# A hybrid decoder layer on eight cores: work handed between VectorE, ScalarE and GpSimd, and stage joints reordered

## The chip, the cores and the metric

The kernel runs on all 8 cores of one Trainium2 chip. Each core computes 2048 tokens of one sequence with no exchange between cores. The metric is the device time of the slowest core in microseconds (us), as the median of several runs.

## What is computed

One layer of a decoder trunk, batch 2, 8192 tokens, model width 1024:

```
hn = RMSNorm(x);  [q|k|v|u] = hn @ W_in + b_in          # 512 + 128 + 128 + 512 columns
attention: 8 query heads, 2 key heads, window 128, partial rotary, learned sinks
    m = max(max(s), sink);  p = exp(s - m);  o = (p / (sum p + exp(sink - m))) @ v
state space: 32 groups of 16 channels, 64 complex states;  y = gelu(ssm(u));  ssm = y * sigmoid(y @ w_glu + b_glu)
h = x + concat(RMSNorm(attn), RMSNorm(ssm)) @ W_out
up = conv3(RMSNorm(h) @ w_up) + conv_b                   # 2 x 2816 channels, causal, 3 taps per channel
h = h + (silu(gate) * val) @ w_down;  out = RMSNorm(h)
```

A core needs the states that earlier tokens leave behind, so it also projects u for the 6144 tokens before its own (zeroed by flags where there are none).

## The kernel before

Each engine has one hand-written program (`pe`, `act`, `dve`, `pool`, and `sp` for most DMAs). Engines wait for each other by counting semaphores: `up(name, event)` raises one at an instruction's end, `at(name, event)` is the value to wait for, `end(name)` its last. Each engine executes strictly in its written order. The work falls into stages, and the `PH_...` lists name the semaphores that every engine waits for at a stage's end.

**Rows, projections and attention (`PH_A`).** 64 tiles of 128 rows; a generator `order()` makes one list of steps, `PLAN`, that all engines walk through, each doing its part of a step. Tile t: SP loads 128x1024 rows into one of three buffers (`xload`); ScalarE squares them and forms the reciprocal root (`square`); VectorE scales them to bf16 (`norm`, L993); TensorE turns them by eight transposes (`turn`, L518); ScalarE copies the turned rows out of PSUM (`turned`, L797); TensorE projects them to u (`project_u`, L529) and, for the window's tiles, to q, k, v (L562); VectorE adds the bias (`u_out`, L1002). From tile `NA` = 40 on, 17 attention blocks run beside the remaining tiles, one a step, spread over five steps each: `scores` (TensorE, L573, L576), `maxima` (VectorE: row maxima L1041, their negative L1044, sink minus maximum `esk` L1048), `expo` (ScalarE, eight exponentials that also sum, L804), `turn_p` and the copies of the turned probabilities (L585, L1188), `denominators` (VectorE: sum L1052, reciprocal L1054), `values` (TensorE, L594), `heads` (VectorE: scaling L1061, sum of squares L1064), the norm of the attention rows (ScalarE L846, L848; VectorE `attb` L1178), their turn and copy (L602, L851). In twelve of these steps GpSimd and VectorE also build state-space matrices (`weight`: L1166 on VectorE, L1417 and L1422 on GpSimd). Transposes of all kinds share two PSUM banks in turn (`tp_bank`); from tile 40 on u has one bank. In the list before, an attention step has, for every engine, u of the tile before, the scores, then the turn of the next tile; the same order, u before the turn, holds for the last steps without scores.

**State space (`PH_P`, `PH_C`).** After the constants cs1, cs2 have been loaded, VectorE builds output matrices (L1223 to L1234). Then four rounds k of four steps q of two groups: earlier states are summed (`earlier`), TensorE makes input products (`inputs`, L645, L649), VectorE rotates them (L1261, L1265), scans, rotates back (L1284, L1285), TensorE makes output products (`outputs`, L662 to L664), VectorE adds the skip term (L1291), ScalarE applies the Gelu (L892). SP writes y to DRAM and reads it back with channels on partitions; `by_tokens` casts it (L1471, L1473). Weights of the next stage are loaded by the same queue through three buffers and cast by ScalarE (`gate_weights`).

**Gating and output projection (`PH_D`).** 20 blocks (5 token chunks by 4 channel tiles): product (`glu`, L700), sigmoid (L909), product with y (`gated`, VectorE, L1320), bf16 copy (GpSimd, L1436), square (ScalarE, L916), sum over channels by a product with ones in fp32 (`square_sum`, L709). Then 17 row tiles: output projection (`oproj`, L727), residual (L1344, L1346), norm (L1354), turn (L736), copy (L940).

**Feed-forward (`PH_E`).** 22 channel tiles by 5 token chunks of 410 are 110 tiles k. Each has a gate and a value half in one of eight PSUM banks, eight products each (L759); ScalarE evacuates with bias and the last tap (L958), VectorE adds two taps to each half (L1371), ScalarE applies SiLU (L963), GpSimd multiplies gate and value (L1460) and casts the weights of the next channel tile (L1444, L1448).

**Heads (the last stage).** 16 row tiles by two halves, 22 products each (L769); VectorE adds the residual (L1388) and applies the last norm (L1392).

The lines that set the order of the taps and of the gating sums before:

```python
            for i in range(2):
                e.scalar_tensor_tensor(a, ps[(2 * k + gv) % 8][:, 1 - i:n + 1 - i], cw3[:, ch, 1 - i:2 - i], a, ALU.mult, ALU.add).then_inc(*up("tap", (k, gv, i)))
                e.wait_ge(*at("tap", (k, gv, i)))
```

## Time and profile before

| | |
|---|---|
| Median of 3 runs | 1319.82 us (1318.36 to 1334.47) |
| Profiled execution | 1321.35 us, span 1319.8 us on its slowest core (all cores 1312.3 to 1319.8) |
| Busy | TensorE 1008.6 us, VectorE 910.8, ScalarE 659.4, GpSimd 326.5 |
| Stages | rows and attention to 446, state space to 672, gating to 711, output projection to 797, feed-forward 806 to 1151, heads 1159 to 1313 |

The profile is one execution, recorded on the slowest core. In its rows PE is TensorE's products, PEld its weight loads, DVE VectorE, ACT ScalarE, POOL GpSimd, SPq SP's DMA queue; L12 is a line of the kernel. A row of the order of time gives start and duration in us, the operation with its output and inputs, how many (x8), and in brackets how long the engine sat idle before it and what ended that.

### The profile page before, as it was taken

How to read it: one execution, taken by the hardware profiler on the slowest of the kernel's cores; microseconds unless marked ns; L12 is line 12 of the kernel's file. 1: busy time of each engine (PE TensorE's matmuls, PEld its weight loads, DVE VectorE, ACT ScalarE, POOL GpSimd, SP SyncE). 2: the span in 40 equal slices, each digit the busy share in tenths (PEclk: the TensorE clock that was granted, in tenths of full speed). 3: DMA queues.
4: the chain of work that ended last, by engine and by line, in shares of the span. 5: the costliest groups of instructions: out<-in, count | busy, mean ns of one | idle time of the engine just before them, and what ended most of it. 6: DMA issues, size and time to landing. Idle time of an engine off the chain costs nothing.

```text
span 1319.8 us, 20771 instructions; the slowest of 8 cores (1312.3 to 1319.8 us)
## 1 busy us (share of the span) xinstructions
PE 1008.6 (76%) x6004; PEld 504.9 (38%) x6004; DVE 910.8 (69%) x1427; ACT 659.4 (50%) x1318; POOL 326.5 (25%) x251
## 2 busy tenths in 40 slices
PE   3689999777787422323159986999999999789997
PEld 1355554344444211211013443554444444334443
DVE  3565789789887489788444994888888888822322
ACT  4686342677688445542453554655555555511111
POOL 1414454333300100000011002455545554400000
PEclk9999999689799856556579997999999999989999
DMA  8954232111112032034530653222222223132322
GB/s 244 280 166 120 78 97 76 48 49 49 49 57 73 17 50 54 11 64 112 148 93 1 239 208 129 111 97 97 96 97 96 96 103 115 40 112 96 124 100 96
DMA packets 46415, 131.65 MB, mean 100 GB/s; under 512 B 13832, under 2 KB 18312, under 8 KB 43088
## 3 DMA queue, kind: packets, MB, share of 16 engines
q1 hardware_dynamic: 45568, 127.96, 31.0%
q0 software_dynamic: 736, 2.36, 0.6%
q8 instruction: 51, 0.84, 0.3%
q14 instruction: 60, 0.49, 0.1%
HBM read 107.67 MB, written 20.99 MB: 97 GB/s over the span
## 4 chain that ended last, share of the span: by engine, by line
PE 37%; DVE 37%; issue 12%; DMA 6%; ACT 6%; DVEq 2%; SPq 1%; POOL 0%; ACTq 0%; POOLq 0%
PE psum L769 12%; DVE accg L1371 10%; DVE accv L1371 10%; PE psum L562 6%; PE psum L529 5%; DMA xt<-xw 3%; PE psum L727 3%; DVE mx L1041 2%; PE psum L759 2%; ACT pbf L804 1%; DMA gs<-Zp 1%; ACT hnb L783 1%; DVE hnb L993 1%; ACT hnT L797 1%; PE psum L518 1%
## 5 line engine op out<-in xcount | busy, mean ns | idle before, releaser
L759 PE MATMUL psum<-hn2T,wub 128*128 128x412 bf16 (+1 forms) x1760 | 336.4, 338 | 13.6 <-POOL wub L1444 9.7
L759 PEld LDWEIGHTS psum<-hn2T,wub 128*128 128x128 bf16 x1760 | 160.4, 97 | 189.5 <-issue 82.3
L1371 DVE SCALAR_TENSOR_TENSOR accg<-psum,cw_s,accg 128x410 f32<-128x410 f32 (+1 forms) x220 | 141.8, 645 | 46.3 <-DVE accv L1371 18.0
L1371 DVE SCALAR_TENSOR_TENSOR accv<-psum,cw_s,accv 128x410 f32<-128x410 f32 (+1 forms) x220 | 141.8, 645 | 32.6 <-DVE accg L1371 19.2
L769 PE MATMUL psum<-wdb,actT 128*128 128x512 bf16 x704 | 154.0, 382 | 12.6 <-POOL actT L1460 12.6
L1460 POOL TENSOR_TENSOR actT<-accg,accv 128x410 bf16<-128x410 f32 (+1 forms) x110 | 116.1, 1056 | 170.9 <-DVE accv L1371 163.7
L529 PE MATMUL psum<-winu,hnT 128*128 128x512 bf16 x512 | 131.1, 402 | 21.3 <-ACT hnT L797 19.6
L963 ACT ACTIVATE accg<-accg 128x410 f32<-128x410 f32 (+1 forms) x110 | 60.0, 545 | 146.2 <-DVE accg L1371 146.0
L769 PEld LDWEIGHTS psum<-wdb,actT 128*128 128x128 bf16 x704 | 69.3, 99 | 97.3 <-issue 15.5
L797 ACT ACTIVATE hnT<-psum 128x1024 bf16<-128x1024 bf16 x64 | 65.3, 1020 | 80.2 <-PE psum L518 80.2
L783 ACT ACTIVATE hnb<-xt 128x1024 bf16<-128x1024 f32 x64 | 68.1, 1064 | 35.9 <-DMA xt<-xw 35.8
L562 PE MATMUL psum<-hnT,winq 128*128 128x512 bf16 (+2 forms) x440 | 85.8, 350 | 0.0
L976 ACT ACTIVATE osq<-ob 128x1024 bf16<-128x1024 f32 x16 | 16.9, 1056 | 133.0 <-DVE ob L1388 133.0
L958 ACT ACTIVATE accg<-psum,cb_s,cw_s 128x410 f32<-128x410 f32 (+1 forms) x110 | 74.6, 678 | 13.4 <-PE psum L759 13.4
L1002 DVE SCALAR_TENSOR_TENSOR ub<-bub_s,flags_s,psum 128x512 bf16<-128x512 f32 x64 | 47.5, 743 | 47.9 <-PE psum L529 47.7
L958 ACT ACTIVATE accv<-psum,cb_s,cw_s 128x410 f32<-128x410 f32 (+1 forms) x110 | 75.2, 684 | 8.4 <-PE psum L759 8.3
L1388 DVE TENSOR_TENSOR ob<-psum,hr 128x512 f32<-128x512 f32 x32 | 22.1, 692 | 83.0 <-PE psum L769 83.0
L529 PEld LDWEIGHTS psum<-winu,hnT 128*128 128x128 bf16 x512 | 49.6, 103 | 75.8 <-issue 35.4
L1436 POOL CAST mixS<-gs 128x408 bf16<-128x408 f32 (+1 forms) x20 | 11.1, 555 | 247.2 <-DVE gs L1320 247.2
L662 PE MATMUL psum<-P,CL 128*128 128x257 bf16 x32 | 12.0, 374 | 75.4 <-DVE P L1285 75.4
L804 ACT ACTIVATE pbf<-psum,negm 128x256 bf16<-128x256 f32 x136 | 62.3, 487 | 12.8 <-DVE negm L1044 12.8
L993 DVE TENSOR_SCALAR hnb<-xt,sst 128x1024 bf16<-128x1024 f32 x64 | 58.6, 916 | 11.5 <-ACT sst L787 8.0
(223 smaller groups left out, 1644.3 us busy)
## 6 DMA issues: line engine op xcount, KB each, us to landing
xt<-xw SPq DMA_DIRECT2D x64, 512.0 KB, 3.7
wus<-wup SPq DMA_DIRECT2D x22, 1024.0 KB, 5.8
wds<-wdown SPq DMA_DIRECT2D x22, 512.0 KB, 3.6
xr<-xo SPq DMA_DIRECT2D x16, 512.0 KB, 3.8
hs<-xr SPq DMA_DIRECT2D x16, 512.0 KB, 2.6
hr<-hs SPq DMA_DIRECT2D x16, 512.0 KB, 4.0
out<-ob SPq DMA_DIRECT2D x16, 512.0 KB, 2.9
wst<-win SPq DMA_DIRECT2D x15, 512.0 KB, 8.3
```

The costliest lines, as they stand in the source:

```text
L529: ins = e.matmul(ps[u_bank(t)], h[:, dc, t % 8, :], winu[:, dc, :], start=(dc == 0), stop=(dc == 7))
L562: ins = e.matmul(o[:, 0:num], winq[:, dc, ch * 128:(ch + 1) * 128], cols(hn, dc), start=(dc == 0), stop=(dc == 7))
L759: ins = e.matmul(ps[(2 * k + gv) % 8][:, 0:n + 2], wub[fc % 2][:, dc, gv * 128:(gv + 1) * 128], hn2T[:, dc, t0:t0 + n + 2], start=(dc == 0 ...
L769: ins = e.matmul(ps[(n % 2) * 2 + hf], actT[:, f, n * 128:(n + 1) * 128], wdb[:, f, hf * 512:(hf + 1) * 512], start=(f == 0), stop=(f == N ...
L783: e.activation(hnb[s], xt[s], AF.Square, scale=1.0 / 32, accum_out=sst[s][:, 0:1]).then_inc(*up("sq", t))
L797: e.activation(hnT[h_buf(s)][:, :, t % 8, :], psb[4 + k % 2].rearrange("p (c t) -> p c t", c=8), AF.Copy).then_inc(*up("hnT", t))
L804: e.activation(pbf[n % 2][:, h, :], ps[h // 2][:, h % 2 * 256:h % 2 * 256 + 256], AF.Exp, bias=negm[:, h:h + 1], scale=0.125, accum_out=rs ...
L958: e.activation(acc[k % 3][:, 0:n], ps[(2 * k + gv) % 8][:, 2:n + 2], AF.Identity, bias=cb[:, ch:ch + 1], scale=cw3[:, ch, 2:3]).then_inc(* ...
L963: e.activation(a, a, AF.Silu).then_inc(*up("silu", k))
L993: e.tensor_scalar(hnb[s], xt[s], sst[s][:, 1:2], None, ALU.mult).then_inc(*up("hn", t))
L1371: e.scalar_tensor_tensor(a, ps[(2 * k + gv) % 8][:, 1 - i:n + 1 - i], cw3[:, ch, 1 - i:2 - i], a, ALU.mult, ALU.add).then_inc(*up("tap", ( ...
L1460: e.tensor_tensor(actT[:, fc, t0:t0 + n], accg[k % 3][:, 0:n], accv[k % 3][:, 0:n], ALU.mult).then_inc(*up("act_out", k))
```

## The change

It does not alter what is computed. Its parts:

1. **Attention steps.** From tile 41 on the norm of the rows moves from VectorE to GpSimd (`hn_p`); from tile 40 on the copy of the turned rows moves from ScalarE to VectorE (`hnT_v`). Three small operations move from VectorE to GpSimd: `esk` (sink minus maximum), `den` (the denominators' sum), `att_hn` (scaling of the attention rows). VectorE's `heads` goes behind the copies of the probabilities. In attention steps the scores go behind the turn of the tile; after the last attention step the turn of a tile goes ahead of the u product of the one before.
2. **State space.** cs1 and cs2 are loaded at tile 56. `inputs` runs two steps ahead of `outputs`, `earlier_inputs` of the next round one step sooner. The order of the gate weights' loads and casts changes (six loads ahead of the last rows); the last cast is split by columns, half on ScalarE and half on VectorE, in place of 96 and 32 partitions. A small sigmoid at the stage's end has its function table loaded there.
3. **Gating.** Four square buffers; GpSimd adds each pair of squares, TensorE sums ten pairs in place of 20 blocks. The first feed-forward weights have buffers of their own, are loaded at the end of the state-space stage and cast behind the last gating copy.
4. **Feed-forward and heads.** The first tile's products go ahead of the last two row turns; the feed-forward then waits for three semaphores in place of the whole list. The taps alternate between gate and value. The heads use banks 4 to 7 and wait for single taps and products in place of the stage's end.

```diff
@@ order()
-            if i >= NA:
+            if NA <= i < NA + 17:
                 yield "u", i - 1
-                if i - NA < 17:
-                    yield "scores", i - NA
             if i < NT:
                 yield "tile", i
-            if 0 < i < NA:
+            if 0 < i < NA or i >= NA + 17:
                 yield "u", i - 1
+            if NA <= i < NA + 17:
+                yield "scores", i - NA
@@ pe(): state space
             inputs(4 * k)
+            inputs(4 * k + 1)
             for q in range(4 * k, 4 * k + 4):
-                if q % 4 < 3:
-                    inputs(q + 1)
-                elif k < 3:
+                if q % 4 < 2:
+                    inputs(q + 2)
+                elif q % 4 == 2 and k < 3:
                     earlier_inputs(k + 1)
                 outputs(q)
@@ pe(): gating
+        def square_sum(p):
+            c, m = divmod(p, 2)
+            e.wait_ge(*at("gsum", p))
+            if m == 0 and c > 0:
+                e.wait_ge(*at("gms", c - 1))
+            e.matmul(ps[2][0:1, 0:8 * GC[c][1]], ones, sq2[2 * p % 4][:, 0:8 * GC[c][1]], start=(m == 0), stop=(m == 1)).then_inc(*up("gss", p))
@@ pe(): output projection, feed-forward, heads
+            if n == 17:
+                e.wait_ge(*at("hn2T", 4))
+                product_up(0)
             if n >= 2:
                 turn_rows(n - 2)
-        for s in PH_D:
+        for s in ("gstd", "res", "hn2T"):
             e.wait_ge(*end(s))
+        for k in range(1, 5 * NFC):
+            product_up(k)
-        for s in PH_E:
-            e.wait_ge(*end(s))
...
-                if n >= 2:
-                    e.wait_ge(*at("fin", (n - 2, hf)))
+                b = 4 + n % 2 * 2 + hf
+                e.wait_ge(*at("fin", (n - 2, hf)) if n >= 2 else at("tap", (5 * NFC - 4 + n, hf, 1)))
                 for f in range(NFC):
+                    if f == NFC - 1 and hf == 0:
+                        if n == 0:
+                            e.wait_ge(*at("wd", f))
+                        e.wait_ge(*at("act_out", 5 * f + (128 * n + 127) // 410))
@@ act()
+                if n < NA:
+                    turned(n)
...
+            if k == 3:
+                for i in range(3):
+                    gate_weights(i)
...
-                    for i in range(3 * (q - 12), min(10, 3 * (q - 12) + 3)):
+                    for i in ((3, 4, 5), (6, 7), (8,), (9,))[q - 12]:
                         gate_weights(i)
-        by_tokens(e, 3, 0, 96)
+        half_by_tokens()
+        e.activation(gs[0][:, 0:2], scalars, AF.Sigmoid).then_inc(*up("sig", "table"))
@@ dve()
+        def turned(t):
+            s = t // 8
+            e.wait_ge(*at("hn_tp", t))
+            e.wait_ge(*at("u_acc", t - 8))
+            e.tensor_copy(hnT[h_buf(s)][:, :, t % 8, :], psb[4 + tp_at[hnT_of(t)] % 2].rearrange("p (c t) -> p c t", c=8)).then_inc(*up("hnT_v", t))
...
+        for k in range(5 * NFC):
             for i in range(2):
-                e.scalar_tensor_tensor(a, ...)
-                e.wait_ge(*at("tap", (k, gv, i)))
+                for gv in range(2):
+                    tap(k, gv, i)
@@ pool()
+            if step == "early" and 0 <= n - 4 < 17:
+                e.wait_ge(*at("att_rstd", n - 4))
+                if n > 4:
+                    e.wait_ge(*at("att_tp", n - 5))
+                e.tensor_scalar(attb, att, arstd, None, ALU.mult).then_inc(*up("att_hn", n - 4))
+            if step == "early" and 0 <= n - 2 < 17:
+                i = n % 2
+                e.wait_ge(*at("esk_exp", n - 2))
+                if n - 2 >= 2:
+                    e.wait_ge(*at("att", n - 4))
+                e.tensor_tensor(rden[i], rsum[i], esk[i], ALU.add).then_inc(*up("den", n - 2))
+            if step == "tile" and NA <= n < NT - 1:
+                s = (n + 1) % 3
+                e.wait_ge(*at("rstd", n + 1))
+                e.tensor_scalar(hnb[s], xt[s], sst[s][:, 1:2], None, ALU.mult).then_inc(*up("hn_p", n + 1))
+            if step == "max":
+                e.wait_ge(*at("neg", n))
+                if n >= 2:
+                    e.wait_ge(*at("den", n - 2))
+                e.tensor_tensor(esk[n % 2], sinkb, negm, ALU.add).then_inc(*up("esk", n))
...
+            if k % 2:
+                e.wait_ge(*at("gsq", k))
+                a, b = (sq2[(k - 1 + i) % 4][:, 0:8 * nb] for i in range(2))
+                e.tensor_tensor(a, a, b, ALU.add).then_inc(*up("gsum", k // 2))
@@ sp()
+            if t == NA + 16:
+                e.wait_ge(*at("lb_tp", 11))
+                for dst, src in ((cs1, cs1_d), (cs2, cs2_d)):
+                    e.dma_start(out=dst.rearrange("p g c -> p (g c)"), in_=src).then_inc(*up("cl_in", "all", 16))
...
-            for i in range(3 * (q - 11), min(10, 3 * (q - 11) + 3)):
+            for i in ((6, 7, 8), (9,), (), ())[q - 12]:
                 gate_weights(i)
+        e.dma_start(out=wus0.rearrange("p c n -> p (c n)"), in_=wup_d[0]).then_inc(*up("wu_in", 0, 16))
```

## Rows read from the trace of the kernel before

**Rows 1.** Chain of work that ended last, share of the span by engine.
```profile
PE 37%; DVE 37%; issue 12%; DMA 6%; ACT 6%; DVEq 2%; SPq 1%; POOL 0%; ACTq 0%; POOLq 0%
```
**Rows 2.** Busy us by stretch: PE, PEld, DVE, ACT, POOL; clock, DMA share, GB/s.
```profile
672.00:711.00 39.00, 33.07 (x120) 8.48 (x118) 20.26 (x25) 22.04 (x41) 11.05 (x20) 0.97 0.12 42
806.00:1151.00 345.00, 336.16 (x1760) 160.21 (x1758) 278.74 (x433) 190.00 (x329) 173.42 (x151) 0.99 0.27 97
```
**Rows 3.** Order of time, feed-forward, VectorE: one pair of taps.
```profile
901.93 1.39 DVE L1371 SCALAR_TENSOR_TENSOR accg<-psum,cw_s,accg 128x408 f32<-128x408 f32 x2 [0.17 <-DVE accv L1371]
```
**Rows 4.** Groups by line: busy us, mean ns; idle us before, by releaser.
```profile
L1371 DVE SCALAR_TENSOR_TENSOR accg<-psum,cw_s,accg 128x410 f32<-128x410 f32 (+1 forms) x220 | 141.8, 645 | 46.3 <-DVE accv L1371 18.0 <-ACT accg L958 15.6 <-ACT accv L958 1.2
...
L709 PE MATMUL psum<-sq,ones 128*1 128x408 f32 (+1 forms) x40 | 17.0, 506 | 5.6 <-DVE srow L1325 3.0 <-ACT sq L916 2.6
...
L1291 DVE SCALAR_TENSOR_TENSOR Zp<-Zo,dsk_s,psum 128x257 f32<-128x257 bf16 x32 | 14.0, 476 | 4.3 <-PE psum L664 4.3
...
L1261 DVE TENSOR_TENSOR tm<-psum,C 128x512 f32<-128x512 f32 x16 | 11.0, 688 | 15.4 <-PE psum L645 15.4
```
**Rows 5.** Order of time: joints ahead of and behind the feed-forward, and the end.
```profile
796.10 1.03 ACT L940 ACTIVATE hn2T<-psum 128x1024 bf16<-128x1024 bf16 x1 [1.26 <-PE psum L736]
...
805.71 16.50 PE L759 MATMUL psum<-hn2T,wub 128*128 128x412 bf16 x79 [9.71 <-POOL wub L1444]
...
810.81 11.16 PEld L759 LDWEIGHTS psum<-hn2T,wub 128*128 128x128 bf16 x64 [0.19 <-issue]
...
1158.63 13.75 PE L769 MATMUL psum<-wdb,actT 128*128 128x512 bf16 x54 [12.62 <-POOL actT L1460]
...
1162.42 9.46 PEld L769 LDWEIGHTS psum<-wdb,actT 128*128 128x128 bf16 x44 [0.27 <-issue]
...
1312.78 0.69 DVE L1388 TENSOR_TENSOR ob<-psum,hr 128x512 f32<-128x512 f32 x1 [4.06 <-PE psum L769]
```
**Rows 6.** Order of time: row maxima of attention blocks 0, 2, 3 and 16.
```profile
231.34 2.28 DVE L1041 TENSOR_REDUCE mx<-psum 128x8 f32<-128x2048 f32 x1
...
250.83 2.29 DVE L1041 TENSOR_REDUCE mx<-psum 128x8 f32<-128x2048 f32 x1
...
264.16 2.29 DVE L1041 TENSOR_REDUCE mx<-psum 128x8 f32<-128x2048 f32 x1
...
401.62 2.28 DVE L1041 TENSOR_REDUCE mx<-psum 128x8 f32<-128x2048 f32 x1
```
**Rows 7.** Single lines: duration ns min/median/max, first and last start, forms.
```profile
L1048 DVE TENSOR_TENSOR esk<-sink_s,negm x17: 166/1902/1929, 234.1 to 404.4; 128x8 f32<-128x8 f32 x17
...
L993 DVE TENSOR_SCALAR hnb<-xt,sst x64: 739/753/2727, 11.4 to 433.8; 128x1024 bf16<-128x1024 f32 x64
...
L1199 DVE COPY Zp<-psum x12: 677/683/692, 60.2 to 444.7; 128x1024 bf16<-128x1024 bf16 x12
...
L1320 DVE TENSOR_TENSOR gs<-gs,Zp x15: 882/891/1180, 675.4 to 705.7; 128x408 f32<-128x408 f32 x9, 128x416 f32<-128x416 f32 x6
...
L1422 POOL TENSOR_TENSOR xb<-X,X x12: 2338/2345/2359, 231.6 to 357.0; 128x1024 bf16<-128x1024 f32 x12
...
L1436 POOL CAST mixS<-gs x20: 527/527/1051, 676.4 to 709.1; 128x408 bf16<-128x408 f32 x12, 128x416 bf16<-128x416 f32 x8
...
L1448 POOL CAST wdb<-wds x22: 1030/1037/1042, 819.5 to 1148.6; 128x1024 bf16<-128x1024 f32 x22
...
L1460 POOL TENSOR_TENSOR actT<-accg,accv x110: 1042/1056/1063, 816.9 to 1157.3; 128x410 bf16<-128x410 f32 x88, 128x408 bf16<-128x408 f32 x22
```
**Rows 8.** Order of time: a late tile's projection, and the first state-space instruction.
```profile
434.89 1.89 PE L529 MATMUL psum<-winu,hnT 128*128 128x512 bf16 x8 [1.43 <-ACT hnT L797]
...
451.00 0.64 DVE L1223 TENSOR_SCALAR cs_s<-cs_s,sgn_s 128x512 f32<-128x512 f32 x1 [5.63 <-DMA cs_s<-cs]
```
**Rows 9.** Order of time: Gelu of the last round's first step, and the last cast.
```profile
633.39 0.63 ACT L892 ACTIVATE Zp<-Zp 128x514 f32<-128x514 f32 x1 [26.75 <-DVE Zp L1291]
...
667.63 3.65 DVE L1473 CAST Zo<-z 32x2056 bf16<-32x2056 f32 x1 [21.99 <-DMA z<-gs]
```

More of the change, by code:

```diff
@@ L292, in build_program @@
     wglub = bf("wglub", 4 * 512).rearrange("p (c n) -> p c n", c=4)
-    sq2 = [f32("sq20", 416)]
+    sq2 = [f32(f"sq2{i}", 416) for i in range(2)]
     top[0] = R_T + 4096
     wstD.append(f32("wstD2", 1024))
-    sq2.append(f32("sq21", 416))
+    sq2 += [f32(f"sq2{i}", 416) for i in range(2, 4)]
+    assert top[0] <= R_T + 6144
     top[0] = R_K
@@ L702, in glu @@
             ins.then_inc(*up("glu", k))
-        def square_sum(k):
-            c, m = divmod(k, 4)
-            e.wait_ge(*at("gsq", k))
+        def square_sum(p):
+            c, m = divmod(p, 2)
+            e.wait_ge(*at("gsum", p))
             if m == 0 and c > 0:
                 e.wait_ge(*at("gms", c - 1))
-            e.matmul(ps[2][0:1, 0:8 * GC[c][1]], ones, sq2[k % 2][:, 0:8 * GC[c][1]], start=(m == 0), stop=(m == 3)).then_inc(*up("gss", k))
+            e.matmul(ps[2][0:1, 0:8 * GC[c][1]], ones, sq2[2 * p % 4][:, 0:8 * GC[c][1]], start=(m == 0), stop=(m == 1)).then_inc(*up("gss", p))
         e.wait_ge(*at("gated", "ones"))
-        for k in range(22):
+        for k in range(24):
             if k < 20:
                 glu(k)
-            if k >= 2:
-                square_sum(k - 2)
+            if k >= 4 and k % 2 == 0:
+                square_sum(k // 2 - 2)
         def oproj(n):
@@ L741, in pe, with product_up @@
             e.matmul(ps[2][0:r, 420 + n:421 + n], srow[0:1, t0:t0 + r], ones[0:1], start=True, stop=True).then_inc(*up("gcol", n))
-        for n in range(19):
-            if n < 17:
-                oproj(n)
-            if n >= 2:
-                turn_rows(n - 2)
-        for s in PH_D:
-            e.wait_ge(*end(s))
-        for k in range(5 * NFC):
+        def product_up(k):
             fc, c = divmod(k, 5)
@@ L879, in gate_weights, with half_by_tokens @@
                 e.activation(woutb[:, i - 2, :], wstD[i % 3], AF.Copy, scale=gmix[:, i - 2:i - 1]).then_inc(*up("w_out", i))
+        def half_by_tokens():
+            for i in range(4):
+                e.wait_ge(*at(f"y_in{i}", 12 + i))
+            e.activation(ybq[3][:, 0:1024].rearrange("p (j t) -> p j t", t=8), by_token(z3)[:, 0:128, :], AF.Copy).then_inc(*up("y_bf", "last"))
         tables(0)
@@ L1188, in dve @@
                     e.tensor_copy(ptb[:, 8 * half:8 * half + 8, :], psb[4 + tp_at[f"pt{half}", n - 2] % 2].rearrange("p (j q) -> p j q", j=8)).then_inc(*up(f"pt{half}", n - 2))
-            if step_ == "tile" and n + 1 < NT:
+            if step_ == "early" and 0 <= n - 3 < 17:
+                heads(n - 3)
+            if step_ == "tile" and n < NA:
                 norm(n + 1)
+            if step_ == "tile" and n >= NA:
+                turned(n)
             if step_ == "u":
@@ L1307, in dve @@
             y_out(4 * k + 3)
-        by_tokens(e, 3, 96, 128)
+        for i in range(4):
+            e.wait_ge(*at(f"y_in{i}", 12 + i))
+        e.tensor_copy(ybq[3][:, 1024:8 * NJ].rearrange("p (j t) -> p j t", t=8), by_token(z3)[:, 128:NJ, :]).then_inc(*up("y_bf1", "last"))
         for s in PH_C:
@@ L1327, in dve @@
             gated(k)
-            if k % 4 == 1 and k > 4:
+            if k % 4 == 3 and k > 4:
                 sums(k // 4 - 1)
@@ L1362, in dve, with tap @@
             e.wait_ge(*end(s))
-        def taps(k, gv):
+        def tap(k, gv, i):
             fc, c = divmod(k, 5)
@@ L1368, in taps @@
             a = (accg, accv)[gv][k % 3][:, 0:n]
-            e.wait_ge(*at("evac", (k, gv)))
+            e.wait_ge(*at("evac", (k, gv)) if i == 0 else at("tap", (k, gv, 0)))
+            e.scalar_tensor_tensor(a, ps[(2 * k + gv) % 8][:, 1 - i:n + 1 - i], cw3[:, ch, 1 - i:2 - i], a, ALU.mult, ALU.add).then_inc(*up("tap", (k, gv, i)))
+        for k in range(5 * NFC):
             for i in range(2):
-                e.scalar_tensor_tensor(a, ps[(2 * k + gv) % 8][:, 1 - i:n + 1 - i], cw3[:, ch, 1 - i:2 - i], a, ALU.mult, ALU.add).then_inc(*up("tap", (k, gv, i)))
-                e.wait_ge(*at("tap", (k, gv, i)))
-        for k in range(5 * NFC):
-            for gv in range(2):
-                taps(k, gv)
+                for gv in range(2):
+                    tap(k, gv, i)
         for s in PH_E:
@@ L1449, in pool @@
         weight_up(0)
+        for s in PH_D:
+            e.wait_ge(*end(s))
         weight_up(1)
@@ L1531, in sp @@
         e.wait_ge(*at("rot", (11, 1)))
-        for i in range(3):
+        for i in range(6):
             gate_weights(i)
@@ L1572, in sp @@
             e.dma_start(out=wds, in_=wd_v[:, fc, :]).then_inc(*up("wd_in", fc, 16))
-        for s in PH_E:
-            e.wait_ge(*end(s))
+        e.wait_ge(*end("up"))
         e.dma_start(out=lnf, in_=lnf_d).then_inc(*up("lnf_in", "all", 16))
```

99 lines of the change are left out of this document (47 added, 52 removed).

## The prediction

> **What bounds the kernel now.** I read the chain that ended last first, then a table of busy times by stage, then the order of time inside each stage. The chain [rows 1] is shared almost evenly by TensorE and VectorE, so no one engine sets the time: each stage has its own last wait. I go through them from the end.
>
> *Feed-forward (806 to 1151).* TensorE counts as busy for 336.16 of 345.00 us, VectorE for 278.74 [rows 2], but the busy TensorE is the one that is held back. From 810.81 on, before any bank had to be waited for, 64 products took 11.16 us, 174 ns each [rows 5]; 1760 at that pace are 307 us. VectorE sets the 344: two taps on one accumulator take 1.39 us, 0.17 us pass, the next pair follows [rows 3]. That is 2 x 1.56 = 3.12 us per token tile against 16 x 0.174 = 2.79 us of TensorE. Of VectorE's 3.12 only 4 x 0.645 = 2.58 us are taps; the rest is waits of one tap for the one before it [rows 4].
>
> *Joints.* TensorE sits idle 9.71 us ahead of the feed-forward, until GpSimd has cast the first weights, and 12.62 us ahead of the heads [rows 5].
>
> *Attention steps (17, each marked by its row maxima).* From 231.34 to 401.62 they take 10.64 us on average; plain ones about 10.75, some 13.3 (250.83 to 264.16), the last three 7.9 [rows 6]. VectorE sets the plain ones. The small sum for the sink has 8 columns, yet its median is 1.902 us against 0.166 at best [rows 7]: it lasts until GpSimd's large product, running beside it, has ended.
>
> *State-space stage.* VectorE's chain, which waits 15.4 us in all for input products and 4.3 us for output products [rows 4]; at its end it waits 21.99 us for transfers [rows 9]. *Gating (672 to 711):* TensorE, 33.07 of 39.00 us [rows 2].
>
> **The change part by part.** The sum is made against the profiled execution: span 1319.8 us, 1321.35 with what lies around it, 1.5 above the median 1319.82.
>
> 1. *Feed-forward and heads.* Taps now alternate between the two accumulators, so a tap waits for one that ended a tap earlier; four independent ones cost 2.58 us, below TensorE's 2.79. The first weights are loaded and cast during gating, the first tile's 16 products are put ahead of the last two row turns, and TensorE no longer waits for the whole feed-forward before the heads, which take the banks whose taps end first. Worked forward: the last turned rows are copied at 796.10 + 1.03, TensorE goes on at 797.2 [rows 5]; 109 tiles x 16 x 0.1744 = 304.1; 704 head products at 9.46 / 44 = 0.215 are 151.4; from the last head sum to the end, 1312.78 to 1319.8, 7.0 as now [rows 5]. That ends at 1259.7, **60 us earlier**. TensorE ran its first feed-forward products at 0.34 us until 810.81 and its first head products at 0.43 until 1162.42; heads following directly lose none of that, the feed-forward may lose up to 2.5 after the pause between the turns, so I take 58. ScalarE and GpSimd stay under 2.79 us per tile (two evacuations and a SiLU; an elementwise product of 1.056 [rows 7] plus a fifth of two weight casts). If the taps keep today's 3.12 us, the gain is the two joints and the first tile, about 22.
>
> 2. *Attention steps.* VectorE gives away the sink's sum (1.90 in a plain step), the norm (0.75), the scaling of the attention rows (half the norm's columns, 0.4) and the denominators' sum (as small as the sink's, 0.17): 3.2 us. It takes the copy of turned rows, 0.68 at the rate of its other PSUM copy [rows 7]. It also gets a new wait: its reciprocal needs the denominators, and those stand on GpSimd behind the sink's sum, which starts only after the maxima, and the scaling. GpSimd's casts of 408 and 1024 columns, 0.527 and 1.037 [rows 7], give 0.83 ns a column and 0.19 us for an instruction: 0.2 + 0.6 + 0.2, about 1.1 us with the handovers. Behind that reciprocal on VectorE stand the copies of the turned probabilities, and behind those TensorE's next turn. GpSimd's step becomes at most 2 x 2.345 (its two weight products [rows 7]) + 1.04 (norm) + 1.0 = 6.7 us, inside 9.6.
>
>    No row shows the square of the attention rows meeting GpSimd. Bounds: nothing, like the PSUM taps that keep 645 ns beside GpSimd [rows 4], or a wait for the end of GpSimd's weight product, like the sink's sum. It reads two SBUF operands like that sum, so I take 0.7. Net per plain step 3.2 - 0.7 - 1.1 - 0.7 = 0.7, with the gaps around the four removed instructions 0.9; over nine steps 8. In the three or four long steps a state-space copy on VectorE holds up TensorE and stands behind the sink's sum; it comes 1.9 us sooner: 8. The last three lose the wait and gain the norm: about 1. Together **17** (from -10, if the wait lengthens every step by 0.6, to +30, if neither wait shows). ScalarE loses a copy of 1.03 us [rows 5] per step, which only the last steps feel.
>
> 3. *After the attention steps* turns go ahead of projections on TensorE: its wait of 1.43 us for the copied rows [rows 8] goes, a wait of some 0.5 for the single bank's evacuation is late next. Seven tiles: **8** (3 to 11). The constants of the next stage are loaded some 40 us earlier, in SP's queue ahead of the last seven row loads, which run two steps before their use; without that lead the first of them would come about 3 us late, once. Of the 5.63 us wait [rows 8] about 2 remain, as VectorE's own closing waits end then: **3.6**.
>
> 4. *State-space stage.* Input products are issued two ahead, so of 15.4 us only each group's first wait stays (about 1.5), and next-group products move ahead of the output products, whose wait falls from 4.3 to about 2. One of four groups lies partly in the tail: **14.6** (11 to 16).
>
> 5. *Its tail.* From the Gelu at 633.39 to the end of the last rearrangement, 667.63 + 3.65, it is 37.9 us [rows 9]: SP's queue alternates row transfers with weight loads that wait for ScalarE. Six loads now go first. I follow the queue with 2.5 to 6 us a transfer: last rows land about 29 after that Gelu, the last cast, split by columns, takes half of 3.65: 32. Gain **7** (3 to 12). The new 1 MB weight load stands behind the last rows in that queue. The sigmoid's table is loaded before the stage's closing wait, on the same path as before: 0.
>
> 6. *Gating.* GpSimd adds squares in pairs, which takes half of 17.0 us from TensorE [rows 4], alone worth 8. But here VectorE and GpSimd do not run side by side: a GpSimd cast of 0.527 lasted 1.051 when it met a gated product, and a product of 0.891 lasted 1.180 when it met a cast [rows 7]. If they take turns, a pair costs 2 x 0.89 + 2 x 0.53 + 1.05 = 3.9 us, 39 for ten pairs, against some 35 now; if they overlap, TensorE's 1.3 per column block, 26. So between 4 lost and 9 gained; products issued back to back stand 0.1 closer than their durations, which brings 39 near 36. I take **0**.
>
>    The Trainium skill, "SBUF — State Buffer", section "Who interferes with whom", says that a VectorE instruction with two SBUF inputs and a GpSimd instruction that reads SBUF exclude each other for their whole length. It speaks against this part of the change; the trace agrees (1.051 against 0.527). By it the gating stage loses 4 us, which lies inside the spread below; by full overlap it gains 9.
>
> Sum: 58 + 17 + 8 + 3.6 + 14.6 + 7 + 0 = 108; 1321.35 - 108 = 1213, less 1 to 1.5 for the median: **1212**.
>
> **The rivals.** (a) *Taps stay the bound.* The wait between pairs remains although the operand is ready. For it: 0.17 us pass today also where the pair's input has long been there [rows 3]. Against: that pair waits for its own predecessor. 58 becomes 22: 1248. (b) *GpSimd's queue sets the attention steps.* Six small results in order on one queue, each waited for by another engine; one that waits for ScalarE holds all behind it. For it: GpSimd's step rises by half. Against: 2.9 us of slack. If steps grow to 11.5, 17 becomes -14, and part of the tail's 8 goes: 1245. (c) *The two engines overlap more than I take:* gating 9, attention 25, tail 10: 1195. (d) *Slower.* The row norm on GpSimd, which TensorE's turns wait for. Its kind of instruction is not in the trace there. It decides once it costs over 3.9 us (9.6 less the other 5.7); to be 2% slower it must lose 134 us over 23 tiles, 10 us a norm, ten casts of the same size. (e) *The change does not do what it says:* in-order queues put the old waits back at other places, and it stays within 2%.
>
> **How the numbers follow.** Forecast 0.70, (a) 0.08, (b) 0.11, (c) 0.08, (d) 0.01, (e) 0.02. The forecast's own spread, from the terms' bounds not all at one end, is 1196 to 1232; the range goes on to part of (b) and (c): 1190 to 1240. About 2% is what a measurement can tell from no change. Faster by that 0.96 (all but d, e and a little), within it 0.03, slower 0.01.
>
> **What would show it.** Feed-forward: TensorE's 16 products per tile in 2.79 us, taps in 0.6 us steps, VectorE with idle time; heads starting within 1 us of the last feed-forward product. Attention: maxima 9 to 10 us apart, a wait of about 1 us ahead of the reciprocal, the sink's sum gone from VectorE. Gating: casts and products alternating, about 1.8 us a block. State-space: no waits for input products past a group's first. The prediction is wrong if TensorE's products in the feed-forward wait for weights, if GpSimd is busy through the attention steps, or if the last rows of the state-space stage land later than 32 us after the Gelu.

## The result, and the profile after

The changed kernel takes 1243.7 us (median of 4 runs, 1242.36 to 1245.54) against 1327.1 for the kernel before beside it (4 runs, 1318.36 to 1349.40). In some executions of the kernels here one half of the chip takes longer at a lower granted clock (0.82 for 0.91 in one run of e12 below), and the ratios leave these out: here 0.9393 [0.9313, 0.9473]. The forecast was 1212, its range 1190 to 1240: the change made the kernel faster, but only by three quarters of what the sum said. The profiled execution has a span of 1240.8 us, 79.0 less than before.

The chain that ended last, by engine, has gone from an even share [rows 1] to TensorE:

```profile
PE 59%; DVE 18%; issue 12%; DMA 5%; ACT 3%; POOL 1%; DVEq 1%; SPq 1%; ACTq 0%; POOLq 0%
```

Busy times of the gating and of the feed-forward, to be held against [rows 2], and of the 17 one-column products at the joint behind the gating:

```profile
645.00:686.00 41.00, 27.63 (x100) 8.90 (x98) 24.09 (x25) 20.95 (x40) 31.44 (x31) 0.87 0.12 40
769.00:1081.00 312.00, 308.92 (x1777) 172.85 (x1775) 254.71 (x443) 203.96 (x334) 173.31 (x151) 0.99 0.30 111
...
686.34:693.43 7.09, 7.09 (x35) 7.05 (x36) 0.00 (x0) 0.00 (x0) 0.00 (x0) 0.50 0.00 0
```

The feed-forward is TensorE's now, 308.92 of 312.00 us. In the gating TensorE has less to do and GpSimd nearly three times as much (31.44 for 11.05), and the stretch is longer by 2 us. In the one-column products behind it the granted clock is 0.50, the lower level (1.2 GHz).

VectorE's taps in order of time, against [rows 3]; then groups by line, against [rows 4]:

```profile
901.51 0.64 DVE L1412 SCALAR_TENSOR_TENSOR accv<-psum,cw_s,accv 128x408 f32<-128x408 f32 x1 [0.47 <-ACT accv L998]
902.07 0.64 DVE L1412 SCALAR_TENSOR_TENSOR accg<-psum,cw_s,accg 128x408 f32<-128x408 f32 x1
902.62 0.64 DVE L1412 SCALAR_TENSOR_TENSOR accv<-psum,cw_s,accv 128x408 f32<-128x408 f32 x1
```
```profile
L1412 DVE SCALAR_TENSOR_TENSOR accv<-psum,cw_s,accv 128x410 f32<-128x410 f32 (+1 forms) x220 | 140.7, 640 | 53.3 <-ACT accv L998 53.3
...
L1330 DVE SCALAR_TENSOR_TENSOR Zp<-Zo,dsk_s,psum 128x257 f32<-128x257 bf16 x32 | 14.1, 477 | 1.3 <-PE psum L677 1.1
...
L1300 DVE TENSOR_TENSOR tm<-psum,C 128x512 f32<-128x512 f32 x16 | 10.9, 684 | 2.0 <-PE psum L658 2.0
```

VectorE's idle time in the feed-forward is a wait for ScalarE's evacuation, no longer for its own taps; in the state-space stage the waits of 15.4 and 4.3 us are 2.0 and 1.3. The joints and the end, against [rows 5], and the state-space tail, against [rows 9]:

```profile
776.22 23.95 PE L767 MATMUL psum<-hn2T,wub 128*128 128x412 bf16 x127 [1.27 <-ACT hn2T L980]
...
1081.37 8.80 PE L793 MATMUL psum<-wdb,actT 128*128 128x512 bf16 x40
...
1233.59 0.69 DVE L1429 TENSOR_TENSOR ob<-psum,hr 128x512 f32<-128x512 f32 x1 [4.06 <-PE psum L793]
```
```profile
611.26 0.63 ACT L930 ACTIVATE Zp<-Zp 128x514 f32<-128x514 f32 x1 [2.93 <-DVE Zp L1330]
...
640.59 2.17 ACT L914 ACTIVATE Zo<-z 128x1024 bf16<-128x1024 f32 x1 [9.81 <-DMA z<-gs]
```

The heads follow the last up-projection without a wait. Feed-forward, heads, state space and its tail are as forecast. The row maxima are not, against [rows 6]: blocks 0, 2, 3 and 16, then blocks 7 and 8 for a plain step of 10.56 us, and block 15 for one of the last, 9.46 us (7.94 before).

```profile
229.97 2.28 DVE L1087 TENSOR_REDUCE mx<-psum 128x8 f32<-128x2048 f32 x1
...
247.10 2.28 DVE L1087 TENSOR_REDUCE mx<-psum 128x8 f32<-128x2048 f32 x1
...
258.12 2.29 DVE L1087 TENSOR_REDUCE mx<-psum 128x8 f32<-128x2048 f32 x1
...
301.56 2.28 DVE L1087 TENSOR_REDUCE mx<-psum 128x8 f32<-128x2048 f32 x1
...
312.12 2.28 DVE L1087 TENSOR_REDUCE mx<-psum 128x8 f32<-128x2048 f32 x1
...
386.14 2.29 DVE L1087 TENSOR_REDUCE mx<-psum 128x8 f32<-128x2048 f32 x1
...
395.60 2.29 DVE L1087 TENSOR_REDUCE mx<-psum 128x8 f32<-128x2048 f32 x1
```

Single lines, against [rows 7] (GpSimd's norm, scaling and gating cast; VectorE's gated products, in two groups by their inputs):

```profile
L1468 POOL TENSOR_SCALAR hnb<-xt,sst x23: 2841/2842/2893, 223.8 to 426.4; 128x1024 bf16<-128x1024 f32 x23
...
L1458 POOL TENSOR_SCALAR attb<-att,ast x17: 1562/1562/1564, 261.2 to 419.2; 128x512 bf16<-128x512 f32 x17
...
L1497 POOL CAST mixS<-gs x20: 515/1192/1562, 648.0 to 682.8; 128x408 bf16<-128x408 f32 x12, 128x416 bf16<-128x416 f32 x8
...
L1362 DVE TENSOR_TENSOR gs<-gs,Zp x15: 864/905/1500, 647.0 to 679.4; 128x408 f32<-128x408 f32 x9, 128x416 f32<-128x416 f32 x6
L1362 DVE TENSOR_TENSOR gs<-gs,z x5: 890/1487/1802, 650.6 to 681.0; 128x408 f32<-128x408 f32 x3, 128x416 f32<-128x416 f32 x2
```

The norm costs 2.84 us on GpSimd, the scaling 1.56, nearly three times the 1.04 and 0.6 of the forecast. GpSimd's gating casts went from 0.53 to 1.19 us in the median, and the smaller group of gated products from 0.90 to 1.49. One plain step, VectorE and then GpSimd:

```profile
304.08 0.17 DVE L1092 SCALAR_TENSOR_TENSOR negm<-mx,nsink 128x8 f32<-128x8 f32 x1 [0.24 <-DVE mx L1087]
306.47 0.20 DVE L1096 RECIPROCAL rden<-rden 128x8 f32<-128x8 f32 x1 [2.22 <-POOL rden L1464]
...
308.63 0.70 DVE L1106 SCALAR_TENSOR_TENSOR psum<-att 128x512 f32<-128x512 f32 x1
...
310.50 1.70 DVE L1208 TENSOR_TENSOR X<-pwr,bt 128x1024 f32<-128x1024 f32 x1
```
```profile
304.45 0.20 POOL L1473 TENSOR_TENSOR esk<-sink_s,negm 128x8 f32<-128x8 f32 x1 [0.27 <-DVE negm L1092]
304.64 1.56 POOL L1458 TENSOR_SCALAR attb<-att,ast 128x512 bf16<-128x512 f32 x1
306.17 0.20 POOL L1464 TENSOR_TENSOR rden<-rsum,esk 128x8 f32<-128x8 f32 x1
306.34 2.84 POOL L1468 TENSOR_SCALAR hnb<-xt,sst 128x1024 bf16<-128x1024 f32 x1
309.15 1.97 POOL L1478 TENSOR_TENSOR X<-pwi,bt 128x1024 f32<-128x1024 f32 x1
```

Two things stand out. The reciprocal waits 2.22 us for the denominators (1.1 forecast). And VectorE's product X1 (L1208), 1.21 us elsewhere, takes 1.70: it started at 310.50, GpSimd's product X2 (L1478) ended at 311.12, and X1 lasted 1.1 us past that. A third, in the state-space constants, against the second row of [rows 8]: the scaling takes 2.83 us for 0.64, and ends 0.3 us after a GpSimd memset that began before it (441.85 + 3.51).

```profile
441.85 3.51 POOL L1490 MEMSET TT<- 128x4096 bf16 x1 [12.63 <-issue]
```
```profile
442.81 2.83 DVE L1262 TENSOR_SCALAR cs_s<-cs_s,sgn_s 128x512 f32<-128x512 f32 x1 [3.15 <-issue]
```

### The profile page after: what moved, and what is told of

Its sections match the earlier page's. It is cut to its first block, busy times and chain, and to the rows that moved or that the text cites. A ratio compares the mean times of both kernels' runs of the same rounds, so it can differ in the third digit from the quotient of the medians.

```text
span 1240.8 us, 20610 instructions; the slowest of 8 cores (1233.3 to 1240.8 us)
## 1 busy us (share of the span) xinstructions
PE 976.9 (79%) x5984; PEld 518.3 (42%) x5984; DVE 855.1 (69%) x1377; ACT 645.3 (52%) x1295; POOL 441.7 (36%) x335
## 4 chain that ended last, share of the span: by engine, by line
PE 59%; DVE 18%; issue 12%; DMA 5%; ACT 3%; POOL 1%; DVEq 1%; SPq 1%; ACTq 0%; POOLq 0%
PE psum L767 25%; PE psum L793 12%; PE psum L542 5%; PE psum L575 5%; DMA xt<-xw 3%; PE psum L742 3%; DVE mx L1087 3%; PE psum L589 2%; PE psum L531 2%; PE psum L586 2%; DVE xr L1386 1%; DVE wv L1317 1%; DVE xr L1388 1%; DVE tm L1290 1%; DVE P L1324 1%
## 5 line engine op out<-in xcount | busy, mean ns | idle before, releaser
L767 PE MATMUL psum<-hn2T,wub 128*128 128x412 bf16 (+1 forms) x1760 | 308.3, 338 | 1.3 <-ACT hn2T L980 1.3
L767 PEld LDWEIGHTS psum<-hn2T,wub 128*128 128x128 bf16 x1760 | 172.1, 98 | 136.8 <-issue 3.3
L1497 POOL CAST mixS<-gs 128x408 bf16<-128x408 f32 (+1 forms) x20 | 19.7, 997 | 208.9 <-DVE gs L1362 208.9
L531 PE MATMUL psum<-ident_b,hnb 128*128 128x128 bf16 x512 | 40.9, 225 | 50.1 <-DVE hnb L1033 21.8
L1507 POOL CAST wub<-wus 128x2048 bf16<-128x2048 f32 x22 | 41.6, 1890 | 96.5 <-DMA wus<-wup 96.4
L1451 POOL TENSOR_TENSOR qT<-tA,tB 128x512 bf16<-128x512 f32 (+1 forms) x20 | 44.9, 2265 | 67.9 <-DVE tB L1067 67.8
L821 ACT ACTIVATE hnT<-psum 128x1024 bf16<-128x1024 bf16 x40 | 40.6, 1016 | 51.5 <-PE psum L531 51.5
```

Of the source, the lines that this page charges most:

```text
L531: ins = e.transpose(o[:, c * 128:(c + 1) * 128], hnb[t % 3][:, c * 128:(c + 1) * 128], ident_b)
L767: ins = e.matmul(ps[(2 * k + gv) % 8][:, 0:n + 2], wgt[:, dc, gv * 128:(gv + 1) * 128], hn2T[:, dc, t0:t0 + n + 2], start=(dc == 0), stop= ...
L1451: e.tensor_tensor(dst, a, b, ALU.add).then_inc(*up("rope_add", (w, h, cj)))
```

## The experiments

Each run differs from the changed kernel as its diff, cut to what matters and in short form, says. In this table each profiled span is cut at the same marks: first maxima; last maxima ("17 steps" is the time from the first to the last of the 17); last state-space copy; first product of the output matrices; first gating product; first one-column product; first up-projection; first head; end. All in us; bold are the stretches that a run was made for or moved.

| kernel | maxima | 17 steps | tiles after | constants | state space | gating | output | feed-fwd | heads |
|---|---|---|---|---|---|---|---|---|---|
| before | 231.3 | 170.3 | 43.1 | 7.1 | 220.0 | 39.7 | 94.2 | 352.9 | 161.2 |
| after | 230.0 | 165.6 | 43.4 | 6.8 | 198.9 | 41.7 | 82.6 | 312.4 | 159.4 |
| e1 | 228.2 | **161.3** | **39.7** | 6.8 | 200.3 | 41.1 | 82.6 | 312.4 | 159.5 |
| e2 | 229.3 | **171.1** | 42.8 | 6.8 | 199.6 | 42.1 | 82.5 | 312.6 | 159.3 |
| e3 | 227.2 | **159.5** | 41.7 | 7.1 | 198.3 | 42.0 | 82.4 | 312.4 | 159.3 |
| e4 | 227.9 | **173.6** | 44.2 | 6.8 | 198.2 | 40.8 | 82.6 | 312.4 | 159.4 |
| e5 | 227.1 | **160.0** | 39.7 | 6.8 | 200.4 | 42.2 | 81.7 | 312.4 | 159.4 |
| e6 | 229.6 | 168.3 | 43.4 | 6.8 | 200.2 | **39.0** | **78.4** | 312.3 | 159.7 |
| e7 | 232.4 | 167.5 | 43.4 | **4.4** | 197.3 | 41.0 | 81.6 | 312.3 | 159.4 |
| e8 | 229.6 | 167.2 | 43.4 | 6.8 | 200.1 | 41.1 | 82.4 | **312.4** | 159.5 |
| e9 | 226.2 | **153.6** | **39.5** | 6.8 | 199.8 | 41.6 | 82.2 | 312.4 | 159.2 |
| e10 | 231.7 | 168.3 | 43.4 | 6.8 | 199.0 | 41.4 | 82.8 | **346.0** | 159.2 |
| e11 | 229.0 | **155.2** | **39.1** | **4.1** | 198.6 | **38.6** | **80.1** | 312.4 | 159.3 |
| e12 | 227.9 | 155.2 | **37.1** | 4.1 | 199.4 | 39.0 | 78.5 | 312.2 | 159.3 |

A stretch whose code is untouched repeats within some 3 us (the 17 steps of e6, e7, e8 and e10: 167.2 to 168.3; of the changed kernel 165.6). The exceptions are the one ahead of the first maxima, untouched in every run, 226.2 to 232.4, and the tiles after the steps, 43.4 in all five of these runs.

**e1: denominators first.** Theories: a *wait* (the reciprocal behind GpSimd's scaling) or the *load* of GpSimd sets a step.

```diff
-    attb = att * arstd                   # GpSimd, step "early"
     rden = rsum + esk
+    attb = att * arstd
```

> The changed kernel, with GpSimd's sum for the denominators put ahead of its scaling of the attention rows; the same work, one order different. Theory 'wait' (an attention step is paced by a loop: maxima, negated maxima, GpSimd's sink sum, GpSimd's scaling 1.56 us, GpSimd's denominators, then VectorE's reciprocal and the rest of its step): the 2.22 us of idle ahead of the reciprocal fall to about 0.7, a step goes from 10.56 to 9.1 to 9.4 us (then GpSimd's own six instructions, 9.0 us, are the bound), about -20 us, near 1222. Theory 'load' (GpSimd's sum of work is the bound already): its 9.0 us a step are unchanged, so the step stays within 0.3 us, 1240 to 1245.

1232.8 us, ratio 0.9337 [0.9321, 0.9353]. The reciprocal's wait fell to 0.67, yet a plain step is 10.53. The last steps, without weight products, fell from 9.4 and more to 7.9. VectorE's X1 and GpSimd's X2:

```profile
304.62 0.20 DVE L1096 RECIPROCAL rden<-rden 128x8 f32<-128x8 f32 x1 [0.67 <-POOL rden L1459]
...
308.89 2.98 DVE L1208 TENSOR_TENSOR X<-pwr,bt 128x1024 f32<-128x1024 f32 x1
```
```profile
308.85 1.94 POOL L1478 TENSOR_TENSOR X<-pwi,bt 128x1024 f32<-128x1024 f32 x1
```

VectorE came to X1 7.6 us after the start of its maxima, in place of 8.9, and ended it no sooner, 10.6 us after in both: X1 ends 1.08 after X2 does. Neither theory alone holds. A second loop of the same length lay behind the first: sink sum, scaling, norm and X2 on GpSimd, then X1, maxima and negated maxima on VectorE.

**e2: the norm back on VectorE** (`hn_p` gone, `norm(n + 1)` on VectorE in every tile step).

> The changed kernel, with the norms of the attention steps' tiles (2.84 us each on GpSimd) given back to VectorE (0.75 us each). Theory 'wait': the norm is not in the loop, and VectorE's own work in it grows by 0.75 us less what its X product gains when it no longer meets GpSimd's (0.48): a step of 10.6 to 10.9 us, 0 to +6 us; after the last step the tiles come 8 us sooner; together -8 to 0 us, 1236 to 1244. Theory 'load': GpSimd's step falls from 9.0 to 6.2 us, and the step with it to VectorE's 8.7: -30 us, near 1210.

1244.5 and 1247.5 us, with no ratio on record; plain steps 10.74. Now X2 ends early and X1 is undisturbed, but the wait for the denominators is there again, and VectorE carries 0.75 more:

```profile
307.61 0.20 DVE L1096 RECIPROCAL rden<-rden 128x8 f32<-128x8 f32 x1 [2.22 <-POOL rden L1464]
...
312.31 1.22 DVE L1208 TENSOR_TENSOR X<-pwr,bt 128x1024 f32<-128x1024 f32 x1
```

That is the *wait* theory's step; *load* is out, since GpSimd has 2.84 us less to do and nothing came of it. The 8 us behind the steps did not come: 42.8 in place of 43.4.

**e3: norm and scaling back on VectorE** (e2, and `attb` ahead of `heads` on VectorE).

> The changed kernel, with both GpSimd scalings of the attention steps (norm 2.84, attention rows 1.56) given back to VectorE (0.75 and 0.47); the two small sums stay on GpSimd, the copy of turned rows on VectorE. Theory 'wait': the loop loses 1.56 and gains 1.22 less 0.48: about 9.7 us a step, -14 us, and 8 us after the steps: near 1221. Theory 'load': no more than the run with the norm alone, 1205 to 1212.

Span 1229.9, ratio 0.9317 [0.9295, 0.9339]; plain steps 10.01, 0.3 above the *wait* theory's. Both loops are cut; the step is VectorE's own work and its waits around the maxima.

**e4: the norm as a product.**

```diff
-    hnb = tensor_scalar(xt, rstd, mult)             # GpSimd
+    hnb = tensor_tensor(xt, rstd broadcast, mult)
```

> The changed kernel, with GpSimd's norm written as a product of the tile with its column of factors, broadcast along the row, in place of a scaling by that column. The nearest row is GpSimd's product of two 1024-column tables, 1.97 us, against 2.84 for the scaling. Theory 'wait': the price is one of the form, about 2.0 us; the steps don't move, only the tiles after them come about 3 us sooner: 1238 to 1243. Theory 'load': -0.85 us in each of 17 steps too, near 1226.

1247.8 us, ratio 0.9454 [0.9436, 0.9473]. The norm is 0.95 us cheaper, as hoped, and a plain step 0.87 longer: 11.43, which neither theory had. X2 comes sooner and now meets the square of the attention rows, 0.70 us elsewhere. Here VectorE's square, then GpSimd's norm and X2:

```profile
308.38 2.04 DVE L1106 SCALAR_TENSOR_TENSOR psum<-att 128x512 f32<-128x512 f32 x1
```
```profile
306.08 1.89 POOL L1468 TENSOR_TENSOR hnb<-xt,sst 128x1024 bf16<-128x1024 f32 x1
307.93 1.94 POOL L1478 TENSOR_TENSOR X<-pwi,bt 128x1024 f32<-128x1024 f32 x1
```

**e5: X2 first.** With e1, X2 moved right behind the denominators, where VectorE copies out of PSUM.

> The run with the denominators first, and GpSimd's product for the mixing tables (X2, 1.95 us) moved from behind the norm to right behind the denominators; same work. Theory 'block' (formed from the first four runs: VectorE's product X1, which reads two operands of SBUF, makes no headway while GpSimd's X2 runs, so GpSimd's queue from the sink sum to X2 and then X1 and the maxima form one loop of 10.5 us): X2 now runs beside the copies out of PSUM, X1 takes 1.2 to 1.4 us in place of 2.98, and a step falls to GpSimd's sum of 9.0 to 9.4 us: -15 to -25 us against the changed kernel, 1217 to 1226 (against 1232.8 of the denominators first). Rival 'copies block too': the copies beside X2 take 2 us longer in X1's place, the step stays at 10.3 to 10.6: 1230 to 1235.

1229.6 us, ratio 0.9314 [0.9299, 0.9328]. X1 takes 1.21 and the copies keep their time, so *block* holds for X1; the step that it forecast, 9.0 to 9.4, did not come: it is 10.65. VectorE's next operation took over the wait:

```profile
306.59 0.69 DVE L1103 TENSOR_TENSOR att<-psum,rden 128x512 f32<-128x512 f32 x1 [1.98 <-POOL attb L1469]
...
309.31 1.21 DVE L1208 TENSOR_TENSOR X<-pwr,bt 128x1024 f32<-128x1024 f32 x1
```

There is one buffer for the attention rows, and GpSimd's scaling, now behind X2, still reads it.

**e9: X2 first, the scaling on VectorE**, the norm left on GpSimd.

> The run with X2 first, and the scaling of the attention rows given back to VectorE (0.47 us there, 1.56 on GpSimd); the norm and the two small sums stay on GpSimd. In the X2-first run a step stayed at 10.65 us although X1 took 1.21, because VectorE then waited 1.98 us ahead of the attention rows, whose one buffer GpSimd's scaling still read. Theory 'one buffer': that wait goes, VectorE's step is its own work of 8.5 us and the waits of 0.9 around the maxima: 9.2 to 9.5 us, the run 1212 to 1220. Rival 'always another wait' (a step cannot fall below 10.5 with the norm on GpSimd, for TensorE's turn of the next tile then waits for it): 10.4 to 10.7, 1228 to 1232.

1223.4 us, ratio 0.9271 [0.9254, 0.9287]; plain steps 9.34, in the range of *one buffer*. The time missed its 1220; the four long steps stay at 11.1 to 12.5, which may be why.

```profile
271.77 0.93 DVE L1228 TENSOR_SCALAR attb<-att,ast 128x512 bf16<-128x512 f32 x1
...
304.93 2.28 DVE L1087 TENSOR_REDUCE mx<-psum 128x8 f32<-128x2048 f32 x1
...
314.27 2.28 DVE L1087 TENSOR_REDUCE mx<-psum 128x8 f32<-128x2048 f32 x1
```

So a norm of 2.84 us on GpSimd is no obstacle to steps of 9.34. Three waits were, each as long as the next. VectorE's scaling was not free of GpSimd either: 0.48 us alone, it took 0.70 in five steps, ending 0.28 after X2, and 0.93 in two long ones (the row of 271.77), ending 0.28 after the norm.

**e6: the gating's sums of squares as before.**

```diff
-    e.tensor_tensor(a, a, b, ALU.add)     # GpSimd: sq2 in pairs; 10 products with the ones
+                                          # 20 products with the ones
```

> The changed kernel with the gating's sums of squares as before: 20 products with the ones on TensorE, no sums on GpSimd. If GpSimd's sums and the casts that they delay are what made this stretch longer, the stretch from the first gating product to the up-projection falls from 131.6 us by 4 to 6 us, the 17 one-column products at its joint run at full clock again (3.84 for 7.09 us), near 1238. If the loss is of something else (the weights' cast, the moved loads), the stretch keeps its 131 us, 1242 to 1246.

Ratio 0.9431 [0.9362, 0.9499], which alone decides nothing; the stretches do. From the first gating product to the first up-projection: 117.4 us against 124.3; to the last turned rows, 124.7 against 131.6. GpSimd's casts are at their own price again:

```profile
L1496 POOL CAST mixS<-gs x20: 527/527/534, 651.6 to 684.9; 128x408 bf16<-128x408 f32 x12, 128x416 bf16<-128x416 f32 x8
```

and the 17 one-column products (34 records) took 4.03 us in place of 7.09. TensorE was busy for 7.53 of the 10 us ahead of them at a clock of 1.00; in the changed kernel for 5.73 of 10 at 0.84. Over the products themselves the clock was 0.94, there 0.50:

```profile
687.24:691.26 4.02, 4.02 (x35) 3.98 (x36) 0.00 (x0) 0.00 (x0) 0.00 (x0) 0.94 0.02 4
```

e6 takes this part of the change back as a whole, with its order and its buffers; how much of the gating's 2 us is casts and products taking turns, and how much sums that come later, stays open.

**e7: the table's zeroing later** (`e.wait_ge(*at("coef", (0, 1)))` ahead of GpSimd's memset).

> The changed kernel with GpSimd's zeroing of the state space's table (3.51 us) held back until VectorE has made its first decay tables. If that memset is what makes the constants' scaling 2.83 us for 0.64, the scaling takes 0.64 and all behind it comes 2.2 us sooner, 1240 to 1242; if the zeroed table then comes late for the first outputs, they wait up to 3 us and nothing is gained; if the scaling waits for its data, it ends when it does now.

1241.9 us, ratio 0.9402 [0.9379, 0.9425]. The scaling took 0.49 us, and the constants' stretch went from 6.8 to 4.4:

```profile
447.18 0.49 DVE L1262 TENSOR_SCALAR cs_s<-cs_s,sgn_s 128x512 f32<-128x512 f32 x1 [3.15 <-issue]
```

**e8: taps in pairs; e10: taps in pairs with every wait.**

```diff
-    for i in range(2):
-        for gv in range(2):
+    for gv in range(2):                   # e8
+        for i in range(2):
             tap(k, gv, i)
+            wait for the end of tap (k, gv, i)   # e10 alone: after the second tap too
```

> The changed kernel with the feed-forward's taps in the order of before (both taps of one tile, then both of the other); the weights' loads, the banks of the heads and all else stay. If the interleaving is what gained in the feed-forward, the stretch from the first up-projection to the first head goes back from 312 us to 348 to 353, near 1280; if the earlier weights and banks gained it, it stays below 325.

> The changed kernel with the feed-forward's taps wholly as before: both taps of one half, then of the other, and VectorE waiting for the end of every tap, the second of a pair too (the earlier run in pairs had dropped that last wait, and lost nothing). If the stall of a tap for the one before it, twice a pair, is what bounded the feed-forward, the stretch from the first up-projection to the first head goes from 312 to 345 to 353 us, 1276 to 1284. If the weights and the banks of the heads are the gain, it stays below 325 and the run below 1256.

e8: ratio 0.9430 [0.9406, 0.9454], the feed-forward's stretch 312.4, nothing lost. e10: 1276.7 us, ratio 0.9674 [0.9653, 0.9696], the stretch 346.0. Taps of e8, then of e10:

```profile
901.65 1.39 DVE L1412 SCALAR_TENSOR_TENSOR accg<-psum,cw_s,accg 128x408 f32<-128x408 f32 x2
903.04 1.39 DVE L1412 SCALAR_TENSOR_TENSOR accv<-psum,cw_s,accv 128x408 f32<-128x408 f32 x2
```
```profile
900.51 1.39 DVE L1413 SCALAR_TENSOR_TENSOR accg<-psum,cw_s,accg 128x410 f32<-128x410 f32 x2 [0.17 <-DVE accv L1413]
902.08 1.40 DVE L1413 SCALAR_TENSOR_TENSOR accv<-psum,cw_s,accv 128x410 f32<-128x410 f32 x2 [0.17 <-DVE accg L1413]
```

The gain is the 0.17 us behind each pair. Without that wait a tile needs 2 x 1.39 = 2.78 us of VectorE, just under TensorE's 2.80 (in the changed kernel 776.22 to 1081.37 for 109 tiles); with it 3.12. The alternating order of the changed kernel does shorten VectorE's work, as its taps start 0.55 us apart, but that only left VectorE idle, 0.47 us ahead of the tile shown.

**e11 and e12: the mended kernel.** e11 joins e9, e6 and e7; in e12 the last five tiles also use the attention output's bank.

```diff
-    return 6 + t % 2 if t < NA else 6
+    return 6 + t % 2 if t < NA or t >= NA + 19 else 6      # e12, with the waits to match
```

> The changed kernel with three parts mended at once: in the attention steps the denominators and X2 first and the scaling of the attention rows back on VectorE; the gating's sums of squares as before; the table's zeroing later. If the three are independent, as the stretches of the single runs say, they add: -22 to -30 for the attention steps and the tiles behind them, -6.5 for the gating, -2.3 for the zeroing: 1205 to 1213. If a gain in one is eaten by the next (a later stage waits for a load that no longer has its lead), 1215 or more.

> The run with three parts mended, and the last five of the 64 tiles projected into two banks in turn (the attention output's bank is free by then) in place of one. If the single bank (1.89 us of products, 0.75 of evacuation and the handovers, 2.9 us a tile) is why the stretch from the last maxima to the last state-space copy did not become shorter, the last tiles stand 2.2 to 2.4 us apart and that stretch falls from 39.1 us by 2 to 3.5: 1212 to 1215. If the turns or VectorE pace them, nothing changes: 1215 to 1218.

e11: 1216.3 us, ratio 0.9215 [0.9200, 0.9230]; e12: 1215.3, ratio 0.9216 [0.9198, 0.9234]. Both beat the changed kernel. The stretches of e11 add up from the single runs: the changed kernel's span less what e9, e6 and e7 gained in their own stretches is 1215.6, e11's is 1216.4. It misses its 1213 by the attention steps and the tiles behind them, -14.7 where -22 to -30 was expected. e12's whole time does not stand out from e11's, but its stretch behind the steps is 2.0 us shorter, and that stretch repeats closely: two tiles' products now run back to back.

```profile
412.45 3.62 PE L544 MATMUL psum<-winu,hnT 128*128 128x512 bf16 x16
```

## Why the prediction was wrong

Of 108 us, 79.0 came. By terms, from the two profiled executions:

1. *Feed-forward and heads: 58 forecast, 58.0 measured* (from the last turned rows, at 797.2 and 776.2, to the end: 522.6 to 464.6). e10 shows 33.6 of it to be the taps, so by subtraction the joints and the first tile carry 24, near the 22 that the rival with unmended taps had. TensorE's pace came out as forecast, 2.80 us a tile for 2.79. The reason was half right: not the alternation but the wait dropped behind the second tap does it (e8).

2. *Attention steps: 17 forecast, 4.7 measured* (2.0 to 3.1 in e6, e7, e8 and e10, which keep this code). *This step failed*, first in the price of GpSimd's part: "1.04 (norm)" was 2.84, the 0.6 of the scaling 1.56. Both had been taken from casts, the nearest rows [rows 7], but a scaling by a column is no cast. So the reciprocal's wait of 1.1 became 2.22, and GpSimd's step, "at most 6.7", became 9.0 of 10.56 us: the forecast's own sign, a GpSimd busy through the steps, came up. The second half of the miss is the place of the block. I let the square of the attention rows wait for the weight product, 0.7; with a norm of this length that product fell on X1 instead, for 0.49 (in e4, with a shorter norm, on the square as I had it), and X1 stands right ahead of the maxima that start GpSimd's next round. By the spacing of the maxima the four long steps brought 7.1 of their 8 and the nine others 3.8 of theirs, but the last three lost 6.3 where 1 was to be gained. These have no weight products; with the denominators ahead of the scaling they are as short as before, 7.6 to 8.0 (e1), so there the order of those two alone does it.

   GpSimd's queue thus became a part of the loop, rival (b), but by the order in the queue and not by its sum: with order and one buffer mended and the norm still there, e9's 17 steps take 153.6, 16.7 less than before. That the time lies near (b)'s 1245 is chance: plain steps did not grow to 11.5, and of the 29 us that are missing 17 lie outside the steps.

3. *Tiles after the steps: 8 forecast, -0.35 measured; constants 3.6, 0.3 measured.* TensorE's wait of 1.43 us for the copied rows did go, but new waits came. One is for GpSimd's norm, 3.1 us in three pieces, this the longest:

```profile
423.83 0.61 PE L531 MATMUL psum<-ident_b,hnb 128*128 128x128 bf16 x8 [2.19 <-POOL hnb L1468]
```

Yet the norm is not the main cause: with it back on VectorE the stretch is still 42.8 (e2) and 41.7 (e3). The denominators behind the scaling were worth 3.7 (e1), and the single bank, named as late next at 0.5 a tile, 2.0 over the last five (e12). With both mended the stretch is 37.1, 6.0 less than before; the other 2 stay unaccounted for. The constants came early enough, but VectorE still sat idle for 3.15 us ahead of their scaling where about 2 were forecast, and the memset that used to run mostly during the wait for the constants now met their scaling: 2.4 (e7).

4. and 5. *State space and its tail: 21.6 forecast, 21.1 measured* (first output-matrix product to first gating product). The tail, from the Gelu at 611.26 to the end of the last rearrangement at 642.76, is 31.5 us, 6.4 less than before. The forecast's 32 does not fit its gain of 7: its own 29 + 1.8 is 30.8.

6. *Gating: 0 forecast, -6.2 measured* (to the last turned rows): 2.0 in the gating, 3.2 in the one-column products at the lower clock, 0.9 behind. The gating's loss lies inside my bounds, 4 lost to 9 gained; the clock I had not counted. e6 gives it all back.

The stretch ahead of the first maxima came out 1.4 us shorter, less than it differs from run to run.

The Trainium skill, "SBUF — State Buffer", section "Who interferes with whom", says that a VectorE instruction with two SBUF inputs contends with a GpSimd instruction that reads SBUF. The runs agree for GpSimd's products (beside them X1 took 2.98 us, the square 2.04) and casts. They disagree for its scaling by a column: the square, with two SBUF inputs, took 0.70 beside the norm in the changed kernel, as it does alone. The measurement decides: that form did not hold the square, though it did hold VectorE's own scaling, 0.93 us for 0.48 in e9.
